# Gate tiles instead of convolution tiles beside the triangular solve, with four gate buffers

### What does this kernel compute?

```python
p = xn @ w_in                      # 512 tokens x 1024, columns in three groups
# 1. RWKV-7 branch: r, k, v, decay ...; scan over time -> y_a
S = S * w_t + (S a_t) b_t^T + v_t k_t^T ; y_t = S r_t          # 16 heads x 64
# 2. convolution branch
cx, cb, cc = conv_cols             # 3 x 1024 columns
y_b = cb * causal_dwconv(cc * cx, conv_w)                       # 3 taps
# 3. gates
g = sigmoid(gate_cols + gate_b)    # 2 x 1024 columns
merged = g_a * (y_a @ w_br_a) + g_b * (y_b @ w_br_b)
x = x + merged @ w_mix_out
# then cross-attention, a mixture of experts, a final norm
```

### What was edited?

The order of the 40 tiles becomes: 11 gates, 24 convolution tiles, 5 gates. So the two tiles before the solve and the first nine beside it are gates, the last two beside it and all 22 of the paired chunks are of the convolution, and the last five chunks have the last five gates. The gates get four buffers and four semaphores where they had two. The solve's scratch, which was the gate buffer, is now conv_y. VectorE's places for the work of a tile between the steps of the solve come by a count of 5000 for each tile and 1250 for its cost, where they came by 5500 and 2200. TensorE waits for two gates before the first chunk, where it waited for the first conv_y.

```diff
--- before.py
+++ after.py
@@ -163,9 +163,11 @@
         UNITS = [(w_in, 3 * D, P), (w_in, 3 * D + P, P), (w_in, 3 * D + 2 * P, 3 * 32)]
         for j in range(PAIRS):
             UNITS += [(w_in, D + j * P, P), (w_in, j * P, P), (w_in, 2 * D + j * P, P)]
+        GATES_AHEAD = 11
+        UNITS += [(w_in, GATE0 + n * P, P) for n in range(GATES_AHEAD)]
         for j in range(PAIRS):
             UNITS += [(w_in, CONV0 + q * D + j * P, P) for q in (0, 2, 1)]
-        UNITS += [(w_in, GATE0 + n * P, P) for n in range(2 * KT)]
+        UNITS += [(w_in, GATE0 + n * P, P) for n in range(GATES_AHEAD, 2 * KT)]
         DENSE = len(UNITS)
         for matrix in (w_br_b, w_br_a, w_mix_out, wq_mem, wo_mem):
             UNITS += [(matrix, j * P, P) for j in range(KT)]
@@ -745,6 +747,7 @@
         yT = rkv[:, 0:8, :]
         with ExitStack() as s:
             a = Area(s)
+            GB = 4
             inv = a.sb("inv", [P, 2, C, C])
             state = a.sb("state", [P, PAIRS, HD])
             STAGES = 3
@@ -757,13 +760,12 @@
             conv_x = a.sb("conv_x", [P, T])
             conv_u = a.sb("conv_u", [P, T + 2])
             conv_y = a.sb("conv_y", [P, T])
-            gate = a.sb("gate", [P, 2, T])
-            prod = gate[:, :, :]
+            gate = a.sb("gate", [P, GB, T])
             (clear, rows_in, turned, tt_in0, tt_in1, q_mm, q_ok, u_mm, u_ok, s_mm, s_added, s_ok, y_mm, y_ok) = map(
                 a.sem, ("clear", "rows_in", "turned", "tt_in0", "tt_in1", "q_mm", "q_ok", "u_mm", "u_ok", "s_mm", "s_added", "s_ok", "y_mm", "y_ok"))
             (m_in, solve_step, solved, t_out, cx_ok, cu_ok, c1_ok, c2_ok, c3_ok, yb_ok, yb_out, gate_ok) = map(
                 a.sem, ("m_in", "solve_step", "solved", "t_out", "cx_ok", "cu_ok", "c1_ok", "c2_ok", "c3_ok", "yb_ok", "yb_out", "gate_ok"))
-            gate_out = [a.sem(f"gate_out{n}") for n in range(2)]
+            gate_out = [a.sem(f"gate_out{n}") for n in range(GB)]
             tt_in = [tt_in0, tt_in1]
             staged = [a.sem(f"staged{u}") for u in range(STAGES)]
             turn_bk = (aa, rkv[:, 8:16, :])
@@ -785,6 +787,9 @@
             DONE, BEFORE = 2, 13
             NF = DENSE - FILL
             CONVS = 3 * PAIRS
+
+            def gate_of(f):
+                return f if f < GATES_AHEAD else f - CONVS if f >= GATES_AHEAD + CONVS else None
             PAIRED = NF - BEFORE - NCH
 
             def fillers(c):
@@ -814,14 +819,15 @@
                         sp.dma_start(to[c % STAGES][:, :, :], scr[:, :, c, :].rearrange("j p e -> p j e")).then_inc(staged[c % STAGES], 16)
 
                 def store(f):
-                    if f < CONVS:
-                        if f % 3 == 2:
-                            sp.wait_ge(yb_ok, f // 3 + 1)
-                            sp.dma_start(yb_scr[:, f // 3, :], conv_y[:, :]).then_inc(yb_out, 16)
+                    n = gate_of(f)
+                    if n is None:
+                        j, q = divmod(f - GATES_AHEAD, 3)
+                        if q == 2:
+                            sp.wait_ge(yb_ok, j + 1)
+                            sp.dma_start(yb_scr[:, j, :], conv_y[:, :]).then_inc(yb_out, 16)
                     else:
-                        n = f - CONVS
                         sp.wait_ge(gate_ok, n + 1)
-                        sp.dma_start(gates_scr[:, n, :], gate[:, n % 2, :]).then_inc(gate_out[n % 2], 16)
+                        sp.dma_start(gates_scr[:, n, :], gate[:, n % GB, :]).then_inc(gate_out[n % GB], 16)
 
                 def refill(f):
                     load_raw(sp, KVN + FILL + f + 9)
@@ -846,8 +852,8 @@
                         stage(c + STAGES)
                 store(NF - 1)
                 sp.wait_ge(yb_out, 16 * PAIRS)
-                for n in range(2):
-                    sp.wait_ge(gate_out[n], 16 * KT)
+                for n in range(GB):
+                    sp.wait_ge(gate_out[n], 16 * (2 * KT // GB))
 
             @block.gpsimd
             def _(pool):
@@ -885,14 +891,14 @@
             @block.scalar
             def _(act):
                 def post(f):
-                    if f >= CONVS:
-                        n = f - CONVS
+                    n = gate_of(f)
+                    if n is not None:
                         act.wait_ge(used, made(f))
-                        if n >= 2:
-                            act.wait_ge(gate_out[n % 2], 16 * (n // 2))
-                        nc.scalar.activation(gate[:, n % 2, :], filler_bank(f)[:, :], ACT.Sigmoid, bias=col("gate_b", n)).then_inc(gate_ok, 1)
+                        if n >= GB:
+                            act.wait_ge(gate_out[n % GB], 16 * (n // GB))
+                        nc.scalar.activation(gate[:, n % GB, :], filler_bank(f)[:, :], ACT.Sigmoid, bias=col("gate_b", n)).then_inc(gate_ok, 1)
                         return
-                    j, q = divmod(f, 3)
+                    j, q = divmod(f - GATES_AHEAD, 3)
                     if q == 0:
                         act.wait_ge(used, made(f))
                         if j >= 1:
@@ -943,9 +949,9 @@
             def _(dve):
 
                 def post(f):
-                    if f >= CONVS:
+                    if gate_of(f) is not None:
                         return
-                    j, q = divmod(f, 3)
+                    j, q = divmod(f - GATES_AHEAD, 3)
                     if q == 1:
                         dve.wait_ge(cx_ok, j + 1)
                         dve.wait_ge(used, made(f))
@@ -986,17 +992,17 @@
                     post(f)
                 step = Steps(dve, solve_step)
                 dve.wait_ge(m_in, 16)
-                STEP, TILE = 200, 5500
+                STEP, TILE = 200, 5000
                 posted, work = DONE, 0
                 for n in range(1, C - 1):
                     left, later = n, C - 1 - n
-                    pr = prod.rearrange("p a t -> p (a t)")[:, 0:2 * left * later].rearrange("p (h j t) -> p h j t", h=2, j=left)
+                    pr = conv_y[:, 0:2 * left * later].rearrange("p (h j t) -> p h j t", h=2, j=left)
                     step(nc.vector.tensor_tensor(pr, inv[:, :, 0:n, n:n + 1].to_broadcast([P, 2, left, later]),
                                                  inv[:, :, n:n + 1, n + 1:C].to_broadcast([P, 2, left, later]), ALU.mult))
                     step(nc.vector.tensor_tensor(inv[:, :, 0:n, n + 1:C], inv[:, :, 0:n, n + 1:C], pr, ALU.add))
                     work += 2 * (STEP + 2 * left * later)
                     if posted < BEFORE - 1 and work >= TILE * (posted - DONE):
-                        work += 2200
+                        work += 1250
                         post(posted)
                         ahead(posted)
                         posted += 1
@@ -1041,16 +1047,18 @@
 
                     if ks[0] == 0:
                         before = f - 2
-                        if before >= CONVS:
-                            pe.wait_ge(gate_ok, before - CONVS + 1)
+                        n = gate_of(before)
+                        if n is None:
+                            j, q = divmod(before - GATES_AHEAD, 3)
+                            pe.wait_ge((cx_ok, cu_ok, yb_ok)[q], j + 1)
                         elif before >= DONE:
-                            pe.wait_ge((cx_ok, cu_ok, yb_ok)[before % 3], before // 3 + 1)
+                            pe.wait_ge(gate_ok, n + 1)
                     unit(pe, FILL + f, filler_bank(f), ks)
 
                 for f in range(DONE, BEFORE):
                     filler(f, range(KT))
                 pe.wait_ge(clear, 1)
-                pe.wait_ge(yb_ok, 1)
+                pe.wait_ge(gate_ok, DONE)
                 for c in range(NCH):
                     x, y = c % 2, c % STAGES
                     first = fillers(c)[0]
```

### Where does the old version spend its time?

How to read it: one execution, slowest core, us unless ns; L and a number is a source line. 1 busy time by engine, 2 the same in 40 slices (tenths; PEclk the granted TensorE clock), 3 DMA queues, 4 the chain that set the end, 5 groups by cost and what they waited for, 6 DMA issues and landing times. The chain is left out here.

```text
span 1225.4 us, 19445 instructions
## 1 busy us (share of the span) xinstructions
PE 1147.1 (94%) x7902; PEld 914.4 (75%) x7902; DVE 777.9 (63%) x1185; ACT 606.6 (50%) x915; POOL 75.7 (6%) x135
## 2 busy tenths in 40 slices
PE   6999999999879999998999999999699999999983
PEld 6987777777767777776777888768578877888862
DVE  2126576665766765565775554433558899988867
ACT  5237666661213333333543332234547878878852
POOL 1000000000012111111000000000030000000011
PEclk9999999999989999999999999999799999999996
DMA  9473566467964445563835522300389999999964
GB/s 290 139 238 110 159 197 186 152 214 211 230 169 102 127 127 144 144 164 99 321 130 179 158 87 86 120 18 2 146 267 396 397 400 398 397 401 397 401 247 187
DMA packets 239900, 255.28 MB, mean 208 GB/s; under 512 B 52359, under 2 KB 178465, under 8 KB 237953
## 3 DMA queue, kind: packets, MB, share of 16 engines
q1 hardware_dynamic: 233044, 235.08, 57.7%
q0 software_dynamic: 5760, 14.17, 3.4%
q10 hardware_dynamic: 1005, 4.76, 1.6%
HBM read 212.52 MB, written 41.46 MB: 207 GB/s over the span
## 5 line engine op out<-in xcount | busy, mean ns | idle before, releaser
L240 PE MATMUL bank<-xn_hi,w_hi 128*128 128x512 f32 (+1 forms) x664 | 278.5, 419 | 4.2 <-DVE conv_y L964 3.4
L242 PE MATMUL bank<-xn_hi,w_lo 128*128 128x512 f32 (+1 forms) x664 | 261.8, 394 | 0.0
L241 PE MATMUL bank<-xn_lo,w_hi 128*128 128x512 f32 (+1 forms) x664 | 260.8, 393 | 0.0
L235 DVE TENSOR_TENSOR w_lo<-raw,w_hi 128x1024 fp32r<-128x1024 f32 x106 | 129.7, 1224 | 156.5 <-ACT w_hi L223 156.0
L223 ACT ACTIVATE w_hi<-raw 128x1024 fp32r<-128x1024 f32 x106 | 111.3, 1052 | 107.4 <-PE bank L242 97.6
L240 PEld LDWEIGHTS bank<-xn_hi,w_hi 128*128 128x128 f32 (+1 forms) x664 | 125.1, 188 | 40.4 <-issue 6.7
L241 PEld LDWEIGHTS bank<-xn_lo,w_hi 128*128 128x128 f32 (+1 forms) x664 | 125.3, 189 | 30.4 <-issue 5.7
L242 PEld LDWEIGHTS bank<-xn_hi,w_lo 128*128 128x128 f32 (+1 forms) x664 | 125.2, 189 | 28.7
L1162 DVE TENSOR_TENSOR xn_lo<-piece,xn_hi 128x1024 fp32r<-128x1024 f32 x76 | 88.8, 1217 | 6.1 <-ACT xn_hi L1157 6.1
L1157 ACT ACTIVATE xn_hi<-piece 128x1024 fp32r<-128x1024 f32 x76 | 77.0, 1067 | 21.8 <-PE bank L1777 11.3
L1775 PE MATMUL bank<-xn_hi,x_hi 128*128 128x512 f32 x188 | 76.3, 406 | 5.2 <-DVE xn_lo L1162 5.2
(11 more groups left out here) (370 smaller groups left out, 1961.1 us busy)
## 6 DMA issues: line engine op xcount, KB each, us to landing
raw<-in_w_in SPq DMA_DIRECT2D x66, 512.0 KB, 4.0
piece<-in_w_e_up SPq DMA_DIRECT2D x11, 2048.0 KB, 20.5
piece<-in_w_e_gate SPq DMA_DIRECT2D x9, 2048.0 KB, 18.0
piece<-in_w_e_down SPq DMA_DIRECT2D x9, 2048.0 KB, 20.7
rkv<-in_w_e_gate SPq DMA_DIRECT2D x7, 2048.0 KB, 18.0
rkv<-in_w_e_down SPq DMA_DIRECT2D x7, 2048.0 KB, 20.7
rkv<-in_w_e_up SPq DMA_DIRECT2D x5, 2048.0 KB, 21.8
raw<-in_wkv_mem SPq DMA_DIRECT2D x16, 512.0 KB, 4.3
```

The source lines that it names most:

```text
L235: ops.tensor_tensor(w_lo[:, u % RING, :, 0:wide], raw[:, n % RAWS, :, 0:wide], w_hi[:, u % RING, :, 0:wide].bitcast(F32), ALU.subtract).th ...
L240: nc.tensor.matmul(out[0:wide, :], w_hi[:, n, k, 0:wide], hi[:, k, :], start=first, stop=False)
L241: nc.tensor.matmul(out[0:wide, :], w_hi[:, n, k, 0:wide], lo[:, k, :], start=False, stop=False)
L242: return nc.tensor.matmul(out[0:wide, :], w_lo[:, n, k, 0:wide], hi[:, k, :], start=False, stop=end)
```

### How long did it take before?

| what | value |
|---|---|
| median of 3 runs | 1230.78 us (1227.55 to 1230.79) |
| the profiled execution | 1227.32 us, span 1225.4 us |
| TensorE busy | 1147.1 us, 94% |
| VectorE busy | 777.9 us, 63% |
| ScalarE busy | 606.6 us, 50% |
| first step of the solve, its last operation | start at 293.44 and 357.25 us |
| TensorE in 350 to 360 us | 2.84 us busy, granted clock 0.82 |
| TensorE in 467.6 to 482.5 us | 14.90 us busy, granted clock 1.00 |

### Did it help?

The edit saved 0.92% of the run time.

The changed kernel takes 1219.55 us (median of 4 runs, 1218.05 to 1221.72) against 1230.4 us (4 runs, 1227.55 to 1230.79), a ratio of 0.9908 with a 95% interval of 0.989 to 0.9926. That is 10.85 us less by the medians. The profiled executions took 1218.05 us after and 1227.32 us before.

The account below looks back on a forecast made before the run. TensorE was taken to bound this part wherever it is fed, but it idled behind VectorE's solve. From 1230.8 us, 13 for the earlier start and 2.5 in chunk 0 come off, 0.5 is added: about 1216, range 1210 to 1222.

Parts of the forecast that it names:

- Eleven tiles at TensorE's own pace, chunk 0 at 346: Beside the solve: eleven tiles at 5.5 us each end near 345.8 instead of the recurrence starting at 358.95, gaining 13 us.
- The cause, waits for the stored conv_y and VectorE's work on the convolution: In the solve: ScalarE waits 31.6 us for conv_y's store, making weight splits late; VectorE spends some 10 us on convolution.
- its 10 us: VectorE's convolution work in the solve: about 2.2 us on each of four products, 0.7 us on each of three others.
- VectorE's solve in about 46 us, to end near 340: With gates beside it, the solve takes about 46 us instead of 64, ending before TensorE finishes its tiles at 346.
- Chunk 0 gives back another 2 to 3 us, now at the full clock and with its solved tiles already there: First chunk of the recurrence: full clock and solved tiles already there save another 2 to 3 us.
- The convolution tiles cost the paired chunks at most 1 us: Paired chunks: VectorE has room for the moved convolution work at 14.9 us per chunk, so at most 1 us is lost.
- The way to slower, stores that stand behind the weight loads: Gate stores landing 10 to 12 us late per wait would hold up ScalarE's splits: about 1240 us; slower given 0.03.

### Why was the prediction right?

**The outcome.** The forecast was 1216 us, in 1210 to 1222, and faster; the measured time is 1219.55 us against 1230.4, ratio 0.9908. The main cause is the one forecast: in the kernel before, convolution tiles held VectorE's solve up in two ways, by VectorE's own work on them and by ScalarE's waits for the one buffer conv_y to be stored. TensorE lost 5.2 us in the eleven tiles beside the solve (two waits of 2.16 and 1.21 us, and the slower clock behind the first) and then stood 7.16 us idle until VectorE had solved. With gates in their place chunk 0 of the recurrence starts 61.2 us after the first of these tiles instead of 73.6 us, 12.4 us earlier, and TensorE's own matmuls are what fills the 61.2 us. The forecast saved 15 us in all (13 by the earlier start, 2.5 in chunk 0, less 0.5 for the moved work), and the spans of the two profiled executions differ by 9.2: that the time still lies in the range is owed to its width, 6 us to either side, since one step had the wrong sign.

**Eleven tiles at TensorE's own pace, chunk 0 at 346.** Right: 346.20 us, with 0.34 us of idle time in the tiles.

**The cause, waits for the stored conv_y and VectorE's work on the convolution.** Right, but only as a pair, which the prediction did not say. (It counted ten tiles replaced by gates beside the solve; there are nine. The other two are the first two of a convolution group, and VectorE's first work on them starts only behind the solve, so its 10 us, 10.9 by its own terms, do leave the solve.) With two buffers for conv_y and the order of before, chunk 0 came 3.4 us earlier; with eight of VectorE's operations on the taps left out, 6.0 us, and one buffer, 1.2 us earlier, because ScalarE's waits for the store grew from 31.6 to 35.3 us; with both, 9.9 us earlier, at 1216.33 us against 1228.46. The one limit takes over where the other is lifted. The change lifts both, since a gate tile leaves VectorE only the weight split and its store is not waited for soon.

**VectorE's solve in about 46 us, to end near 340.** Too low: it took 49.0 us, to 343. The prediction gave each gate store some 20 us of room, which was not enough for one of them. It was issued only at 323.29, 15.4 us after its sigmoid had ended, and took another 10.9 us to land. The sigmoid that needed the buffer waited 8.9 us for it, and VectorE 4.73 us behind that. This did not hold up the first matmul of chunk 0, since TensorE was through with its tiles only at 346, but it did hold up the solved tiles, which chunk 0 needs next.

**Chunk 0 gives back another 2 to 3 us, now at the full clock and with its solved tiles already there.** This step failed, in sign: chunk 0 went from 16.7 to 20.6 us and cost 3.9 us. The solved tiles were not there. They were first used at 356.1, 12.9 us after the solve had ended at 343.25, and TensorE, at the full clock, was through with the tile that should cover this at 353.2. Before, the solve ended at 357.5, the solved tiles were in use at 367.7, 10.2 us later, and TensorE's slow clock there (0.77 from 359 to 368 us) had stretched the same tile until they came. Had the solve ended near 340, as forecast, they would by an estimate from these times have come some 3 us earlier, about the length of the wait; no run shows this.

Behind the 2.93 us of idle time the granted clock was 0.56 for 6.9 us. With a twelfth tile moved ahead of chunk 0, and nothing else changed, the wait was gone, the clock stayed at 1.00 and chunk 0 took 14.9 us. So the wait and the slow clock together cost 5.7 us, 2.9 and 2.8, where the slow clock of before had cost 1.8; the difference is the 3.9. This step missed by some 6.4 us, 3.9 lost where 2.5 were to be gained, which is more than the distance from the forecast 15 us to the 9.2 us of the spans: 12.4 - 3.9 = 8.5 is nearly all of the 9.2. The kernel with the twelfth tile was hardly faster as a whole, 1215.48 us with an interval that overlaps that of the changed kernel, since most of the 5.7 us were lost again elsewhere, above all in chunk 11, where TensorE waited 2.92 us for VectorE.

In this trace the matmuls start 0.23 us apart at a granted clock of 1.00 and, behind the idle time, 0.43 us apart, which is the 1.2 GHz level of the two. The Trainium skill tells of such a fall on the page "TensorE: Matmul & The Clock Gate", under "What's actually happening": half rate is the engine's resting state, and activity lifts it to the full one. The trace agrees, as the lower level came right behind the idle time.

That the solved tiles took longer to come back goes with busier transfers. The write of the solved matrices took 5.7 us from issue to landing, with the DMA engines full (share 1.01), and the small loads behind it 3.0 us at the median, at a share of 0.70; before it was 4.7 us at 0.87 and 2.2 us at 0.55. The page "DMA: Bandwidth & Descriptors" of the Trainium skill, under "Latency and other measured facts", has the memory's latency grow with its load; the direction agrees. No run here took the load away at this place, so which transfers delayed it stays open.

**The convolution tiles cost the paired chunks at most 1 us.** Right: chunks 2 to 10 take 14.9 us each as before, with convolution tiles in all of them. Only chunk 1 is longer, 16.75 us instead of 16.27, as TensorE waits 1.82 us there for VectorE's product of a convolution group.

**The way to slower, stores that stand behind the weight loads.** It did not come about, but it is real and was only two buffers away. The changed kernel with two gate buffers instead of four took 1246.17 us against 1230.09, ratio 1.0121: nine waits for a store, 62.3 us in all, and 7.7 to 9.6 us for each of most tiles. With four buffers two such waits were left, 9.3 us in all. The prediction gave this outcome about 1240 us.

### What carries over to other kernels?

When filler work stands beside a serial stage, choose the filler by what it asks of the engine that the stage runs on, and look for a second limit, such as a buffer in the hand of a store, before pricing one alone: lifted singly the two here were worth 3.4 and 1.2 us, together 9.9. Reordered filler needs buffers as deep as the stores are late; count the tiles from the issue of a store, which may stand behind other work in its queue, to its landing. And when a stage starts earlier, work out the chain of waits right behind it anew, at the clock that it will now run at: what a slow clock had covered may come to light.

### What did the runs show of the hardware that was not expected?

The same reordering is worth -11 us with four buffers and +16 us with two, on an engine (ScalarE) that is busy half of the time. And a pause of 2.93 us in a TensorE that had been busy for 68 us, with 0.34 us of idle time in them, was followed by a granted clock of 0.56 over the next 6.9 us, so that its price, 5.7 us, was about double its length.
